# Causal and band masks of an attention kernel: from TensorE matmuls on the scores to GpSimd selects on the exponentials

## The diff under test

The mask matmuls of the selected and the window branch are left out. In their place GpSimd runs an affine select on the 128 columns of P that the mask covers, in place, after the exponential: it keeps an element where query minus key is at least 0 (diagonal), or where key minus query minus 1 is at least 0 (far edge of the window), and writes 0.0 elsewhere. The value matmul of such a tile waits for the select instead of the exponential. The list of stages and the load of the mask table stay as they are.

```diff
+    def affine_select(self, **k):
+        self.before()
+        return self.carry(self.eng.affine_select(**k))
...
+def edge(br, c, j):
+    return br == "win" or (br == "slc" and j >= 4 * c)
...
@@ pe_score
             else:
-                d = (j - 4 * c) * 128
-                masks = [(ident, tri[:, 0:128], slice(d, d + 128))] if j >= 4 * c else []
+                masks = []
                 if br == "slc":
                     lhsT, rhs = KE[g][:, j * 128:(j + 1) * 128], QS[:, h, qs]
                 else:
                     lhsT, rhs = KW[g][:, (j % 8) * 128:(j % 8 + 1) * 128], QS[:, h, qs]
-                    if j < 4 * c:
-                        masks = [(ident, tri[:, 128:256], slice(d + 512, d + 640))]
@@ pe_value
-            pe.wait_ge(*ev.at("p", br, c, h, j))
+            pe.wait_ge(*ev.at("masked" if edge(br, c, j) else "e", br, c, h, j))
@@ act_score
-            act.activation(..., func=AF.Exp, scale=0.125).then_inc(*ev.up("act_exp", "p", br, c, h, j))
+            act.activation(..., func=AF.Exp, scale=0.125).then_inc(*ev.up("act_exp", "e", br, c, h, j))
...
+        def pool_mask(br, c, tile):
+            h, j, lo, hi, first, end = tile
+            d = (j - 4 * c) * 128
+            pt = P.of(br, c, h, j)
+            pool.wait_ge(*ev.at("e", br, c, h, j))
+            if d >= 0:
+                pool.affine_select(out=pt[:, d:d + 128], in_=pt[:, d:d + 128], pattern=[[1, 128]], compare_op=ALU.is_ge, fill=0.0, base=0, channel_multiplier=-1).then_inc(
+                    *ev.up("pool_mask", "masked", br, c, h, j))
+            else:
+                pool.affine_select(out=pt[:, d + 512:d + 640], in_=pt[:, d + 512:d + 640], pattern=[[-1, 128]], compare_op=ALU.is_ge, fill=0.0, base=-1, channel_multiplier=1).then_inc(
+                    *ev.up("pool_mask", "masked", br, c, h, j))
...
@@ gpsimd_program
+                elif stage == "score" and edge(a[0], a[1], a[2][1]):
+                    pool_mask(*a)
```

## The computation

```python
SEQ, ATT_HEADS, HEAD_DIM, KV_GROUPS, WINDOW = 4096, 8, 64, 2, 512

def masked_softmax(s, mask):
    s = jnp.where(mask, s.astype(jnp.float32), -1e30)
    e = jnp.exp(s - jnp.max(s, axis=-1, keepdims=True)) * mask
    return e / jnp.maximum(jnp.sum(e, axis=-1, keepdims=True), 1e-30)
...
        # selected branch: the chosen 64-key blocks, causal
        s_s = jnp.einsum("bqgrd,bgqkd->bgrqk", qb, ks) * scale
        p_s = masked_softmax(s_s, (kpos <= t[None, None, :, None])[:, :, None])
        o_s = jnp.einsum("bgrqk,bgqkd->bqgrd", p_s, vs)
...
        # window branch: the last 512 keys, causal
        mask_w = (wpos[None, :] <= t[:, None]) & (wpos[None, :] > t[:, None] - WINDOW) & (wpos[None, :] >= 0)
        s_w = jnp.einsum("bqgrd,bkgd->bgrqk", qb, kw) * scale
        p_w = masked_softmax(s_w, mask_w)
        o_w = jnp.einsum("bgrqk,bkgd->bqgrd", p_w, vw)
        o = gb[..., 0:1] * o_c + gb[..., 1:2] * o_s + gb[..., 2:3] * o_w
```

## Where the time went without the edit

| | before |
|---|---|
| time, median of 3 runs | 2725.02 us |
| time of the profiled execution | 2731.89 us |
| span of its slowest core | 2730.8 us |
| spans of the 8 cores | 2708.1 to 2730.8 us |
| TensorE busy (matmul) | 2386.1 us, 87% |
| VectorE busy | 1414.7 us, 52% |
| ScalarE busy | 1425.5 us, 52% |
| GpSimd busy | 312.2 us, 11%, 683 instructions |
| chain that ended last | PE 69%, DVE 14%, DMA 6%, issue 5%, ACT 4%, POOL 2% |

### One profiled run, no edit

One profiled execution on the slowest core, in us unless ns is written; L12 is line 12 of the kernel. 1 busy time (PEld: TensorE's weight loads), 2 busy tenths in 40 slices (PEclk: granted clock), 3 DMA queues, 4 the chain that ended last, 5 costly groups with the idle time before them and its releaser, 6 DMA issues.

```text
span 2730.8 us, 47132 instructions; the slowest of 8 cores (2708.1 to 2730.8 us)
## 1 busy us (share of the span) xinstructions
PE 2386.1 (87%) x17602; PEld 1273.5 (47%) x17938; DVE 1414.7 (52%) x3261; ACT 1425.5 (52%) x3020; POOL 312.2 (11%) x683
## 2 busy tenths in 40 slices
PE   4768878987999889998999999998899988998697
PEld 2443434444545445454544455544555454553343
DVE  5746634576454654646556554565433664224532
ACT  2443634256625664267734678356785276765311
POOL 3012111021000210001100110002100021002100
PEclk8989989999999999999999999998999999999899
DMA  9967698953452545434453434534333442234343
GB/s 164 242 156 197 136 163 175 258 185 105 119 188 87 170 109 164 132 98 154 124 175 109 143 97 136 175 110 159 89 102 119 131 147 86 93 101 141 114 132 123
DMA packets 183380, 382.82 MB, mean 140 GB/s; under 512 B 88432, under 2 KB 95600, under 8 KB 183152
## 3 DMA queue, kind: packets, MB, share of 16 engines
q1 hardware_dynamic: 155472, 286.86, 34.2%
q0 software_dynamic: 12560, 37.87, 8.9%
q10 hardware_dynamic: 15120, 55.06, 6.1%
HBM read 346.94 MB, written 48.76 MB: 145 GB/s over the span
## 4 chain that ended last, share of the span: by engine, by line
PE 69%; DVE 14%; DMA 6%; issue 5%; ACT 4%; POOL 2%; SPq 0%; DVEq 0%; ACTq 0%; POOLq 0%
PE psb L147 40%; PE pss L147 16%; PE pso L147 11%; DVE TH L127 3%; DMA UT<-UA 2%; ACT P L155 2%; DVE OXA L123 1%; ACT junk L155 1%; DVE RT L119 1%; DMA UTBF<-OXA 1%; DVE H L119 1%; DVE UTBF L119 1%; POOL RS L119 1%; PE psb L151 1%; DMA WA<-keep_a 1%
## 5 line engine op out<-in xcount | busy, mean ns | idle before, releaser
L155 ACT ACTIVATE P<-pss 128x512 bf16<-128x512 f32 (+1 forms) x1728 | 880.7, 529 | 469.0 <-PE pss L147 434.2
L147 PE MATMUL psb<-UTBF,WB 128*128 128x512 bf16 (+1 forms) x3276 | 872.5, 381 | 35.5 <-DVE TH L127 15.5
L147 PEld LDWEIGHTS psb<-UTBF,WB 128*128 128x128 bf16 x3392 | 306.8, 99 | 297.5 <-DVE TH L127 16.3
L147 PE MATMUL pss<-QS,KE 128*128 128x512 bf16 (+3 forms) x1072 | 397.0, 373 | 48.1 <-ACT P L155 45.8
L147 PEld LDWEIGHTS pso<-VV,P 128*128 128x128 bf16 x4224 | 277.0, 100 | 215.8 <-issue 17.2
L147 PE MATMUL psb<-WB,AT 128*128 128x512 bf16 x1351 | 369.1, 385 | 9.5 <-DVE UTBF L115 4.9
L147 PE MATMUL pso<-VV,P 128*128 128x65 bf16 x4224 | 320.9, 196 | 18.1 <-ACT P L155 10.3
L127 DVE SCALAR_TENSOR_TENSOR TH<-TH,psb 128x512 f32<-128x512 f32 x176 | 120.7, 686 | 268.3 <-ACT TH L155 267.3
L123 POOL TENSOR_SCALAR SUMS<-SUMS 128x1 f32<-128x1 f32 x194 | 60.5, 312 | 1557.4 <-ACT junk L155 1550.4
L155 ACT ACTIVATE TH<-psb 128x512 f32<-128x512 f32 x176 | 104.9, 596 | 186.4 <-PE psb L147 178.2
L127 DVE SCALAR_TENSOR_TENSOR AT<-psb,TH 128x512 bf16<-128x512 f32 x176 | 121.4, 690 | 144.6 <-PE psb L147 142.9
(11 more groups left out here) (228 smaller groups left out, 2927.2 us busy)
## 6 DMA issues: line engine op xcount, KB each, us to landing
WB<-keep_b SPq DMA_DIRECT2D x322, 512.0 KB, 3.6
WA<-keep_a ACTq DMA_DIRECT2D x105, 512.0 KB, 4.7
WB<-wb POOLq DMA_DIRECT2D x46, 512.0 KB, 9.1
keep_b<-WB SPq DMA_DIRECT2D x46, 512.0 KB, 10.2
H<-x SPq DMA_DIRECT2D x32, 512.0 KB, 6.2
out<-FO SPq DMA_DIRECT2D x32, 512.0 KB, 4.4
XT<-x SPq DMA_DIRECT2D x28, 512.0 KB, 4.7
gpost<-gpost SPq DMA_DIRECT2D x24, 512.0 KB, 6.8
```

Of the source, the lines that this page charges most:

```text
L147: return self.carry(self.eng.matmul(*a, **k))
L155: return self.carry(self.eng.activation(**k))
```

## Timing with the edit

The edit hardly moved the run time (-0.42%).

The change makes the kernel 0.4% faster: the ratio of after to before is 0.9958, with a 95% interval of 0.9938 to 0.9978, which on 2725.02 us is 11.4 us.

A forecast was written before the change was run, and what follows sets the result against it. The prediction took TensorE to bound the kernel where the change acts. From 2725 us it took 29 us for removed mask matmuls and added 11 us for select stalls on GpSimd, giving 2707 us, range 2685 to 2745 us.

The forecast's parts named there:

- 18 were forecast: Whole kernel: the forecast gain, from 2725 us to 2707 us; chance of faster by over 0.2% put at 0.68.
- the sum: Whole kernel: 2725 - 29 + 11 = 2707 us, masks removed against stalls added, with no clock term.
- its stalls of 11 us: Selects queued on GpSimd behind square-root chains, waits for sums or waiting weight loads: 11 us added.
- the mechanism of the stalls: GpSimd works in order, so norm work or, in the first chunks, a waiting weight load may delay selects; 11 us.
- one mask holds TensorE for about 0.05 us: Mask matmuls on TensorE: about 0.05 us each at full clock, read from start times in the timeline.
- 39 were forecast: TensorE time held by all 736 mask matmuls at about 0.05 us each: 39 us.
- The 166.0 us of the row: Profile row of the 736 mask matmuls, 226 ns each; the prediction took this as mostly pipeline depth.
- three quarters of the 39 us, 29 us: Share of the removed mask time on TensorE taken to lie on the path: minus 29 us.
- a select alone is hidden: Select between exponential and value matmul, guessed at about 0.4 us: normally hidden, as the value matmul comes three scores later.
- The way to the slower side: Window stages: 0.85 us selects make 58 us of GpSimd time in 50, costing 72 us, about 2768 us; slower's chance 0.20.

## Review

### Why the prediction had the direction right and the gain too large

The main cause of the outcome: removing the 736 mask matmuls made the kernel 25.9 us faster, and the selects gave back 14.4 us of that, because GpSimd runs its queue in order and a few dozen selects stood behind norm steps and behind weight loads that were themselves waiting. In the longest case GpSimd stood 8.10 us in front of a weight load, and TensorE waited 6.80 us for the select behind it. With neither masks nor selects the mean span of the cores was 2691.1 us, with the selects 2705.5, before 2717.0. With the same selects on a spare tile, so that TensorE did not wait for them, it was 2692.6 us. With the matmul mask put back on the 176 tiles that stood behind such work, and the select on the other 560, it was 2694.4 us, and TensorE's waits for selects fell from 29.4 to 1.6 us.

- Right: faster. 11.4 us were measured (ratio 0.9958, interval 0.9938 to 0.9978) where 18 were forecast, and 0.9958 of 2725.02 is 2713.6 us, 7 above the 2707 forecast and inside its range of 2685 to 2745.
- The step that failed: the sum put the change of TensorE's clock at nothing, and so its stalls of 11 us were too small. The selects cost 14.4 us (standard error 1.4). In the traces, as a mean of the eight cores, the part of TensorE's time that the lower clock took was 92.6 us before, 95.5 with neither mask and 101.6 with the selects. That is 9.0 us over the whole change, 6.1 of them from the selects, and it is more than the whole difference between 18 and 11.4 us. The mean granted clock fell from 0.956 before to 0.953 with neither mask and 0.950 with the selects, and it was 0.956 with the 176 masks back. These are one profiled run each; over 27, 10, 32 and 8 dies of all runs it was 0.956, 0.954, 0.951 and 0.956.
- How this loss comes about: on the slowest core of the kernel with the selects, in the last window stage, the clock went to half during a 2.07 us wait for a select, with three shorter waits for exponentials before it (0.38, 0.64 and 0.55 us), and stayed there for 10.2 us; matmuls of 384 and 512 columns took 0.51 and 0.62 us, where they took 0.33 and 0.38 at the full clock. As a mean of the cores this stage had 3.0 us at half clock before and 9.0 us after. By the Trainium skill (TensorE: Matmul & The Clock Gate, Part 1, "What's actually happening") the clock is halved or full by how busy TensorE has been of late; the trace shows those two levels here, and the lower one beside these waits.
- Right: the mechanism of the stalls, a select behind norm steps or behind a weight load. The forecast counted a few waits at full price. In fact there were 31.1 us of them as a mean of the cores, and TensorE's idle time grew by 5.8 us only: its wait for score banks was 9.6 us shorter than with neither mask (85.7 against 95.3 us), and its wait for a result of VectorE 12.3 us shorter (23.7 against 36.0). Idle time and clock make 11.9 of the 14.3 us that the profiled runs lie apart; the other 2.4 us are not explained. With the mask matmul back on 111 tiles behind norm steps alone, the mean span of a die's cores was 7.3 us shorter than with all selects; on 82 tiles behind weight loads alone it was 1.9 us shorter (standard errors 1.6 and 1.7).
- Right: one mask holds TensorE for about 0.05 us and not the 0.226 us of its row. TensorE's work at full clock fell by 38.5 us when the 736 went, 0.052 us each, where 39 were forecast. The 166.0 us of the row would have been a forecast four times too large. By the Trainium skill (TensorE: Matmul & The Clock Gate, Part 1) matmuls of 128 columns start 55.6 ns apart at 2.4 GHz; by that the 736 would hold TensorE for an estimated 41 us, and the trace agrees with its 0.05 us.
- Near: that three quarters of the 39 us, 29 us, lie on the path. Removing the masks won 25.9 us, with a standard error of 1.9, so the 3 us that lack are not clear of noise. In the traces 9.9 of the 38.5 us came back as idle time, which is the quarter that was taken off, and 2.9 as lower clock, which was not counted.
- Right: a select alone is hidden. It takes 0.29 us (median) where 0.4 was guessed, and the value matmul comes three scores later. With 560 selects at the safe places TensorE waited 1.6 us in all.
- The way to the slower side, a select of 0.85 us that overfills GpSimd in the window stages, did not come about. But it named the right place: the stretch of the last window stage took 57.2 us before, 60.0 with the selects and 55.5 with no mask. There the change is a loss, though GpSimd was busy for only 27.76 of 50 us: it was the order of its queue, not its load.
- Not foreseen: nearly all of the net gain came from the middle of the run, 14.9 us between 602 and 2163 us, while the first chunk lost 4.6 us. With no masks at all the first chunk still read 0.9 us longer than before, so part of that may be noise of the start.

### What to carry to other kernels

Work moved to an engine that is 11% busy is not free, and its load is not the measure: look in its queue at what stands ahead of each new instruction, above all an instruction that waits for something else (a buffer written out, a sum of another layer). Price a small matmul by the distance to the next start, not by its duration in the table, and then ask in which stages its engine is the one that is waited for. Give the clock a term of its own: here it fell when matmuls were taken away and again when waits were added, which cost 9.0 us of an expected gain of 18. A mixed form can be best: the cheap offload where the other queue is clear, the old form where it is not; here its mean span was 2694.4 us against 2705.5 for the pure offload and 2717.0 for none. No run moved the selects ahead of the norm steps and loads in GpSimd's queue instead.

### What the runs showed of the hardware

- An affine select over 128 x 128 bf16 on GpSimd took 282 ns at least, 292 in the median and up to 813. By the Trainium skill (GPSIMD Engine Reference, 3.1 Elementwise) a tight loop takes at best some 1.8 cycles per element at 1.2 GHz, which makes an estimated 0.19 us for 128 elements per partition. The rest, an estimated 0.1 us, would be for starting and ending the instruction; no run here separates the two.
- The long ones stand beside VectorE. The 323 selects of the slowest core with no VectorE instruction beside them took 282 to 309 ns. The 27 that stood mostly beside the addition H<-H,TH, which reads two f32 tiles from SBUF, took 558 ns in the median and up to 813. The 37 beside TH<-psb,RS,gpost, which reads one of its tiles from PSUM, took 288 ns in the median. In this timeline of the kernel after, the four selects take 283, 282, 736 and 736 ns. The two long ones stand beside FO<-H,TH and TH<-UTBF,RS,gpost, which read two tiles from SBUF each:

```profile
569.20 0.74 DVE L127 SCALAR_TENSOR_TENSOR TH<-psb,RS,gpost 128x512 f32<-128x512 f32 x1
569.69 1.92 POOL L135 TENSOR_SCALAR_AFFINE_SELECT P<-P 128x128 bf16<-128x128 bf16 x4
569.98 0.78 DVE L119 TENSOR_TENSOR FO<-H,TH 128x512 f32<-128x512 f32 x1
...
570.68 0.77 DVE L127 SCALAR_TENSOR_TENSOR TH<-UTBF,RS,gpost 128x512 f32<-128x512 f32 x1
```

  The Trainium skill (GPSIMD Engine Reference, 1. Specifications) has the two engines share their SBUF interface, with contention where VectorE reads two inputs from SBUF; these rows and the medians agree, and no run here took VectorE's work away to prove it.
- TensorE's granted clock fell when mask matmuls were taken away, and again with the waits for selects. Its mean was 0.953 with no mask matmuls and no waits for selects, and 0.950 when only the selects and their waits were added. With 28 us of these waits taken away and 176 matmuls put back it went from 0.950 to 0.956, which was its value with all 736 matmuls; that run does not separate the waits from the work.
